# Cores 1 and 5: which fp32 blocks of the column stage are split, and where in the weight stream their loads are issued in halves

### Which function is being tuned?

```python
u = rmsnorm(h, g_mix)                      # (1, 512, 2048), float32
z = u @ w_in                               # columns: HGRN2 q,f,i,g; GLA q,k,v,r; gate code
o_h = chunked_gated_recurrence(hq, k_h, hi, log_f)       # 8 heads
o_g = chunked_gated_recurrence(cq, ck, cv, log_alpha)    # 4 heads, after a causal conv
h = h + concat(y_h, y_g) @ w_out
h = h + square(relu(rmsnorm(h, g_mlp) @ w_up)) @ w_down  # w_up 2048x8192, w_down 8192x2048
h = h + sigmoid(rmsnorm(h, g_ple) @ w_pg) * (p @ w_pp)
out = rmsnorm(h, g_final)
```

### What was edited?

Two constants. RAW_ROWS, the raw halves that only kind 2 has in the column stage, keeps those with an odd chunk number: 24 of 48 stay raw, 24 are split. The yield of kind 2 ran from W_up's block 40 (counting from 0) to three quarters of W_down (block 48); it now runs from W_up's block 59 to the end of W_down. That was 24 + 47 blocks in halved loads beside one of w_pp, and is 5 + 64 beside one of w_pp.

```diff
-YIELD = {2: (H_UP + 5 * KT, H_DOWN + 6 * DOWN_CHUNKS), 3: (H_UP + 2 * KT, H_UP + 2 * KT + 24)}
+YIELD = {2: (H_UP + 7 * KT + 6, H_PG), 3: (H_UP + 2 * KT, H_UP + 2 * KT + 24)}
...
-RAW_ROWS = frozenset(hf for hf in range(H_PAIR[1], H_OUT) if not in_pair(hf)[2])
+RAW_ROWS = frozenset(hf for hf in range(H_PAIR[1], H_OUT) if not in_pair(hf)[2] and in_pair(hf)[1] % 2)
 RAW_OF = (RAW_HALVES, RAW_HALVES, RAW_HALVES | RAW_ROWS, RAW_HALVES)
```

### What did one profiled run look like?

How to read it: one execution, slowest core, us unless ns; L and a number is a source line. 1 busy time by engine, 2 the same in 40 slices (tenths; PEclk the granted TensorE clock), 3 DMA queues, 4 the chain that set the end, 5 groups by cost and what they waited for, 6 DMA issues and landing times.

```text
span 869.1 us, 9723 instructions; the slowest of 8 cores (844.0 to 869.1 us)
## 1 busy us (share of the span) xinstructions
PE 659.0 (76%) x2496; PEld 439.1 (51%) x2496; DVE 528.4 (61%) x743; ACT 444.3 (51%) x674; POOL 51.7 (6%) x63
## 2 busy tenths in 40 slices
PE   5788778998999999999557655675665564787786
PEld 3674355555565566766335434454444343544454
DVE  3567576757676999897445434434444343666873
ACT  4555653555563977776344323433433233655672
POOL 1001151004200000000000000000000000000022
PEclk9889989999999999999878787767787787899998
DMA  8996655878799999999999999999999999999970
GB/s 257 327 326 249 255 218 195 290 253 306 271 413 416 421 417 421 422 327 212 216 217 217 218 217 218 215 213 216 217 218 217 215 215 215 349 329 342 338 251 31
DMA packets 35637, 236.38 MB, mean 272 GB/s; under 512 B 4976, under 2 KB 5232, under 8 KB 7664
## 3 DMA queue, kind: packets, MB, share of 16 engines
q1 hardware_dynamic: 35424, 235.08, 91.1%
q10 hardware_dynamic: 144, 0.52, 0.1%
HBM read 235.06 MB, written 0.52 MB: 271 GB/s over the span
## 4 chain that ended last, share of the span: by engine, by line
SPq 30%; DMA 21%; PE 16%; issue 11%; DVE 10%; ACT 8%; POOL 2%; DVEq 0%; ACTq 0%; POOLq 0%
SPq L599 25%; DMA raw<-in_w_pg 8%; DMA raw<-in_w_down 5%; DMA raw<-in_w_up 5%; SPq L601 5%; ACT w_hi L725 4%; DVE lo L1173 4%; DMA raw<-in_w_in 3%; PE ps L2064 2%; PE ps L2065 2%; PE ps L2062 2%; PE ps L1855 2%; DVE t L1257 1%; POOL kq_levels L389 1%; PE ps L2159 1%
## 5 line engine op out<-in xcount | busy, mean ns | idle before, releaser
L1173 DVE TENSOR_TENSOR lo<-raw,w_hi 128x1024 fp32r<-128x1024 f32 x328 | 393.6, 1235 | 275.1 <-ACT w_hi L725 272.9
L725 ACT ACTIVATE w_hi<-raw 128x1024 fp32r<-128x1024 f32 x330 | 335.0, 1050 | 272.4 <-DMA raw<-in_w_down 152.5
L2103 PE MATMUL ps<-w_hi,a_stat 128*128 128x512 f32 x216 | 106.8, 494 | 98.1 <-DVE lo L1173 97.9
L2064 PE MATMUL ps<-w_hi,x_stat 128*128 128x512 f32 x212 | 97.4, 460 | 43.8 <-DVE lo L1173 43.6
L2103 PEld LDWEIGHTS ps<-w_hi,a_stat 128*128 128x128 f32 x216 | 48.3, 224 | 128.2 <-issue 119.0
L1855 PE MATMUL ps<-raw,u_sum 128*128 128x512 f32 x192 | 95.5, 621 | 2.6 <-ACT V L785 1.3
L2104 PE MATMUL ps<-lo,a_stat 128*128 128x512 f32 x216 | 96.2, 445 | 0.0
L2065 PE MATMUL ps<-lo,x_stat 128*128 128x512 f32 x212 | 87.6, 413 | 0.0
L2064 PEld LDWEIGHTS ps<-w_hi,x_stat 128*128 128x128 f32 x212 | 42.7, 202 | 66.4 <-issue 58.7
L1839 PE MATMUL ps<-w_hi,u_own 128*128 128x512 f32 x96 | 52.8, 550 | 2.9 <-DVE lo L1173 2.5
L2104 PEld LDWEIGHTS ps<-lo,a_stat 128*128 128x128 f32 x216 | 48.5, 225 | 11.9 <-issue 2.9
(11 more groups left out here) (234 smaller groups left out, 723.9 us busy)
## 6 DMA issues: line engine op xcount, KB each, us to landing
raw<-in_w_in SPq DMA_DIRECT2D x54, 1024.0 KB, 6.7
raw<-in_w_down SPq DMA_DIRECT2D x94, 512.0 KB, 40.8
raw<-in_w_up SPq DMA_DIRECT2D x40, 1024.0 KB, 22.3
raw<-in_w_up SPq DMA_DIRECT2D x48, 512.0 KB, 39.4
raw<-in_w_down SPq DMA_DIRECT2D x17, 1024.0 KB, 38.1
raw<-in_w_out SPq DMA_DIRECT2D x16, 1024.0 KB, 16.2
raw<-in_w_pg SPq DMA_DIRECT2D x15, 1024.0 KB, 33.3
raw<-in_xT SPq DMA_DIRECT2D x3, 1024.0 KB, 18.6
```

The costliest lines, as they stand in the source:

```text
L725: act.activation(stage(kind, hf), raw_half(hf), ACT.Copy).then_inc(w_hi_ready, 1)
L1173: v.tensor_tensor(lo_half(hf), raw, hi.bitcast(F32), ALU.subtract).then_inc(w_lo_ready, 1)
L2064: pe.matmul(out, stat, hi[:, w], start=first, stop=False)
L2103: pe.matmul(ps[:, bank, :], stat[:, k + i, :], hi[:, w], start=k + i == first, stop=False)
```

### How long did it take before?

| | |
|---|---|
| time, median of 3 runs | 884.63 us (867.42 to 951.13) |
| the profiled execution: time; span of its slowest core | 870.61 us; 869.1 us (core 5) |
| spans of cores 0 to 7 | 861.6, 848.4, 851.2, 844.0, 858.3, 869.1, 852.2, 845.2 us |
| granted clock, cores 0 to 7 | 0.996, 0.905, 0.994, 0.979, 0.994, 0.890, 0.997, 0.984 |
| core 5: busy share of PE, DVE, ACT | 76%, 61%, 51% |
| core 5: loads of W_in issued | 8 to 236 us |
| core 5: loads of W_up issued whole; in halves of 64 rows | 259 to 370 us; 372 to 469 us |
| core 5: loads of W_down issued in halves of 64 rows; whole | 472 to 703 us; 706 to 765 us |
| core 5: rate of its loads, 260 to 372 us | 420 GB/s |
| core 5: chain that ended last: SPq L599 (issue of the halved loads) | 25% of the span |

### Faster or slower?

Run time went up by 2.8%.

The changed kernel took 893.83 us (median of 4 runs, 889.0 to 922.35); the ratio to the kernel before is 1.028, 95% interval 1.0224 to 1.0336. Cores 1 and 5 alone are late: the spans of cores 0 to 7 in the profiled execution (896.16 us) are 856.4, 894.6, 848.1, 843.4, 855.4, 885.0, 850.0 and 841.2 us.

A forecast was written before the change was run, and what follows sets the result against it. It took core 5, ending last, as paced by TensorE until about 260 us and then by its loads. 869 - 3 (column stage) - 2 (yield) - 3 (last loads) = 861 us, range 852 to 876.

The forecast's parts named there:

- the net of the column stage: Column stage of core 5: TensorE's 6 us gain against steps delayed by added VectorE splits, booked as 3 us less in all.
- a gain of 6 us on TensorE: Column stage: split halves and earlier own halves give back 0.2 to 0.3 us for each of 24 halves.
- an unmeasured delay from 31 us of added VectorE work: Column stage: 24 more splits of 1.3 us on VectorE, in a stretch of 200 us, delay some steps of the heads.
- the prices of 2.5 and 2.4 us for a raw and a split half: Column stage, TensorE: four records of 621 ns per raw half, six fp32r matmuls of about 405 ns per split half.
- the case named as the strongest on the other side: Column stage: VectorE falls behind TensorE; ten microseconds pass whole into the loads, core 5 ends at 874 us.
- 2 for the yield: Core 5's W_up and W_down loads: 19 blocks come faster, 17 late blocks slower, about 2 us less.
- 3 for the last loads: End of core 5: it has the last loads partly to itself, 3 us more off its time.
- keeps 406 instead of 335 GB/s: Core 4, later loads: the higher rate lasts some 48 us longer, worth 3.4 MB or 8 us.
- it ends near 852 us: Core 4's end, after losing some 2 us early and gaining 8 us from faster later loads.
- The rest of the sum: Core 5 behind the column stage: everything behind follows the stage's change, so a delay there passes whole into the loads.
- Its start of 869 us: Core 5's end in the kernel before, 869.1 us, the last of the cores, from which the forecast subtracts its gains.

### Why was the prediction wrong?

**The cause of the measured time.** Cores 1 and 5 split 24 more halves (pieces of 128x1024 weights, of which ScalarE writes an fp32r copy and VectorE the remainder) in the column stage. That puts 24 copies of 1.05 us into ScalarE's queue and 24 subtractions of 1.3 us into VectorE's, among the heads' small steps that TensorE needs for its transpositions and scores. TensorE, whose instructions also come in one fixed order, stood still longer (45.2 us of the column stage for 25.2) and then ran at a lower mean clock (0.88 for 0.96). On core 5 the loads of W_up began at 283.2 us instead of 258.7. From there on the loads pace these two cores (while core 5 loads halves of blocks at 218 GB/s, its DMA share is 1.02 and TensorE is busy some 28 of every 50 us), so there was no slack in which to recover. With the splits alone, and the yield (the loads in halves of 64 rows) as before, the kernel took 887.9 us, ratio 1.025. With only the added split work, and TensorE's matmuls as before, it took 884.8 us; with only the new matmuls, and no added split work, 867.4, as much as the kernel before (861.8 to 868.6).

**The step that failed** was the net of the column stage: "I book 3 us less in all". It set a gain of 6 us on TensorE against an unmeasured delay from 31 us of added VectorE work. The gain was there: with the new matmuls alone, TensorE was busy 164.7 us in the stage instead of 170.4. Its source was also the one named, that the next half no longer starts behind fp32 work: the first record of that half took 0.40 us instead of 0.79. But the prices of 2.5 and 2.4 us for a raw and a split half were added up from records that overlap; 48 raw halves filled 95.5 us, 2.0 each. The delay was mis-sized: about 3 us were booked, and cores 5 and 1 began W_up 24.5 and 27.3 us later, the gain already taken off; with only the added split work the stage of core 5 took 217.7 us instead of 195.6. Even the case named as the strongest on the other side, ten microseconds of delay, was less than half of it.

**Why it was mis-sized.** VectorE was busy 69% and ScalarE 55% of the stage before (134.75 and 106.98 of 195.6 us), which read as room. But the room was not where it was needed. The stage is a chain that passes between ScalarE, VectorE, GpSimd and TensorE (ScalarE waited 21.1 us for one VectorE line alone, L1257, from 67 to 250 us of the kernel before). The reading that fits is that a copy or a subtraction of over a microsecond in the wrong place delays the links behind it; no run moved a split within its queue, so this step is argued and not shown. The prediction also took a single engine: ScalarE's share was not in the sum, and with ScalarE's copies alone, VectorE's subtractions cut to 32 columns, W_up already began at 273.9 us, 15 us late. VectorE's full subtractions added 8 us to that. The Trainium skill, TensorE: Matmul & The Clock Gate, section "Architectural detail: the array is 16× 32×32, not 1× 128×128", calls the queues of ScalarE and VectorE strict first-in, first-out. That fits: TensorE hardly waited for a split (2.5 us), but its six longest groups of waits, all for steps of the heads or the emptying of PSUM (the store that matmuls write to), came to 30.7 us, 13.1 of them for one VectorE copy (L1318) that had cost 6.7.

**The clock** was no term of the sum. After a wait of 4.35 us four fp32 records took 3.74 us, where the kernel before waited 1.24 us and took 1.96. With only the split work added, the same records of the column stage took 4.9 us more busy time on core 5 and 11.3 on core 1, at a granted clock of 0.92 and 0.91 for 0.96. So the clock makes a part of the loss, and the idle time (17.2 us more on core 5) the larger one; the two weren't separated by a run.

**The yield** was right where it stood alone. With it alone the kernel took 859.8 us, ratio 0.993, 6 us less on the mean, where the sum had 5 (2 for the yield and 3 for the last loads). In the changed kernel the stretch from the first load of W_up to the last of W_pg took 9.5 us less on core 5: the 19 further whole blocks 49.7 us more, the 70 yielded blocks 324.1 instead of 331.1 for 71, and the whole blocks behind the yield 56.7 instead of 108.9, as they are 17 fewer. On core 1 it took 21.1 us more, 23.3 of them in the yielded blocks, whose loads ran at 216 to 217 GB/s from 600 to 700 us instead of 226 to 228; why is open. So the yield can't be priced from one core of one execution. On the mean of both cores the stretch took 542.8 us before, 540.6 with the yield alone, 547.5 with the splits alone and 548.6 with both. That core 4 later "keeps 406 instead of 335 GB/s" came, as 418. What did not come is its gain: "it ends near 852 us" was 855.4, as it got the loads sooner but had VectorE busy 43.3 of the 50 us from 750 to 800 and multiplied no more than before.

**The rest of the sum** stood on a premise that held: what core 5 loses ahead of W_up it keeps. With the splits alone its first load of W_up was 23.1 us later, and it ended at 882.8 us on the mean of four executions, where seven of the kernel before beside them gave 859.5. The prediction said that a delay there would "pass whole into the loads" and then gave that case too little weight. Its start of 869 us was itself one late execution of core 5 (859.5 us on the mean of the seven), so its 861 us could have come true without any gain.

### What carries over to other kernels?

When a raw operand is to be split by other engines in a stage full of small dependent steps, count the added instructions in each in-order queue, not the free share of the engines, and ask which small step now stands behind each of them; here engines 55% and 69% busy had no room for 24 more instructions of 1.05 and 1.3 us. Before two constants are changed together, judge each by itself, since one gave 0.7% and the other cost 2.5%. And a faster stream to a core that its engines pace brings little: 418 GB/s instead of 335 left core 4 with as many matmuls in the same 50 us.

### What did the runs show of the hardware?

A core whose loads go to 64 rows at a time ran at 216 to 219 GB/s with its DMA share at 1.02 (core 5 after, 600 to 800 us), half of the 420 that it had with whole loads before, from 260 to 372 us, while its neighbour read at 142. The neighbour then read at 395 to 423. The Trainium skill, DMA: Bandwidth & Descriptors, section "Rules for kernel authors", says that two transfers to disjoint halves of the partitions serialize, as they share the same 16 engines. The DMA share of 1.02 agrees: halved loads leave no engine free. That the rate halves is read from this trace.

GpSimd slowed with VectorE's added subtractions and not with ScalarE's copies. Its multiplication t<-t of 128x128 took 500 ns before, 549 with ScalarE's share alone, 1104 with the whole split work and 1202 in the changed kernel, and its busy time in the column stage was 34.9, 34.7, 39.7 and 41.2 us. The Trainium skill, SBUF — State Buffer, section "Who interferes with whom", says that a VectorE instruction with two inputs in SBUF contends with a GpSimd instruction that reads SBUF; the four runs agree. How much of the delay of the column stage comes by this way wasn't measured.

Plain fp32 matmuls of 128x512 stand in the trace as two records of 592 ns each (median), the fp32r ones as one of 397. The records overlap, so their lengths don't add up to time: from start to start four fp32 records took 1.32 us (119.92 to 121.24 us, core 5 before), and six fp32r ones 1.47 (130.11 to 131.58 us, core 5 after). The first fp32r record after an fp32 one is the dearer, 0.79 us in that place against 0.40 behind fp32r: u_own's w_hi matmuls averaged 550 ns before, and 500 with half of the fp32 halves replaced and no added split work.
